# Attention's job order moved by a chunk, and transposed gate and up products in the experts

### Which function is being tuned?

```python
def cmp_block(j):                                  # per 128 queries
    sc = einsum('bqgrd,bngd->bgrqn', qb, kc) * scale - slopes * dist
    pc = masked_softmax(sc, c_end <= t)
    oc = einsum('bgrqn,bngd->bqgrd', pc, vc)
    imp = einsum('bgrqn,nj->bgqj', pc, overlap)
    top, idx = lax.top_k(where(valid, imp + where(forced, BIG, 0), -BIG), 8)
...                                                # selected and window: softmax(q k - slope * dist) v
def expert_block(args):                            # per 128 sorted rows of one expert
    tok, w, e = args
    xb = hp[tok]
    y = (silu(xb @ w_g[e]) * (xb @ w_u[e])) @ w_d[e]
    return y * w[:, None]
```

### Which lines change?

In attention the maxima, the final reduction of them ("fin"), the transposes of extra rows ("Xm") and the normalisation ("norm") take other places in the filler, and `spread` now also asks ahead of a score group: the extra rows of the group after the next score job, and the "fin" two score jobs ahead. In the experts, gate and up products take the weight matrix as the stationary operand and xT as the moving one, 128 columns each, so that silu and h come out transposed.

```diff
@@ spread
-        if x[0] == "S" and x == score_jobs(*x[1:4])[0]:
-            need = ("Xm",) + x[1:4]
+        for ahead, kind in ((1, "Xm"), (2, "fin")):
+            soon = [y for y in body[k:] if y[0] == "S"][ahead:ahead + 1]
+            if x[0] != "S" or not soon or soon[0] != score_jobs(*soon[0][1:4])[0]:
+                continue
+            need = (kind,) + soon[0][1:4]
@@ attention_order
     def probs(t):
-        return [("norm", t, 0), ("norm", t, 1), ("Xc", t, 0), ("Xc", t, 1), ("cv", t)]
+        return [("Xc", t, 0), ("Xc", t, 1), ("cv", t)]
+
+    def norms(t):
+        return [("norm", t, 0), ("norm", t, 1)]
...
     def window(t):
-        return ([("Xb", t)] + largest(t, 0, 0) + largest(t, 0, 1) + [("Xm", t, 0, 0), ("Xm", t, 0, 1)])
-    seq = first(0) + probs(0) + [("blocks", 0)] + window(0)
+        a, b = largest(t, 0, 0), largest(t, 0, 1)
+        return [("Xb", t)] + a + b[:1] + [("Xm", t, 0, 0)] + b[1:] + [("Xm", t, 0, 1)]
+    seq = first(0) + norms(0) + probs(0) + [("blocks", 0)] + window(0)
...
-        filler = []
-        rows = largest(t, 1, 0)
+        a, b = largest(t, 1, 0), max_jobs(t, 1, 1)
         if more:
-            filler += rows[:2] + first(t + 1) + rows[2:] + probs(t + 1)
+            q, c = first(t + 1)[:4], first(t + 1)[4:]
+            filler = a[:2] + q[:2] + a[2:4] + q[2:] + a[4:] + c[:1] + b[:1] + [("Xm", t, 1, 0)] + c[1:]
+            filler += b[1:4] + norms(t + 1) + b[4:] + probs(t + 1) + [("fin", t, 1, 1), ("blocks", t + 1)]
+            filler += [("Xm", t, 1, 1)] + window(t + 1)
         else:
-            filler += rows
-        filler += [("Xm", t, 1, 0)] + largest(t, 1, 1)
-        if more:
-            filler += [("blocks", t + 1)]
-        filler += [("Xm", t, 1, 1)]
-        if more:
-            filler += window(t + 1)
+            filler = a + b[:2] + [("Xm", t, 1, 0)] + b[2:] + [("fin", t, 1, 1), ("Xm", t, 1, 1)]
@@ experts, TensorE
-                        for k in range(KD):
-                            last = nc.tensor.matmul(G[:, :], xT[:, k, :], wg[par][:, k, :],
-                                                    start=(k == 0), stop=(k == KD - 1))
+                        for f in range(KF):
+                            for k in range(KD):
+                                last = nc.tensor.matmul(G[:, f, :], wg[par][:, k, ts(f, P)], xT[:, k, :],
+                                                        start=(k == 0), stop=(k == KD - 1))
                         last.then_inc(s_g, 1)
...
                         transpose_x()
+                        pe.wait_ge(s_wd[par], ep * 16 + 16)
                         pe.wait_ge(s_h, g + 2)
-                        for k in range(KF):
-                            last = nc.tensor.transpose(TH[:, k, :], h[:, ts(k, P)], K.ident[:, :])
-                        last.then_inc(s_th, 1)
-                        pe.wait_ge(s_wd[par], ep * 16 + 16)
-                        pe.wait_ge(s_hT, g + 1)
                         pe.wait_ge(s_ye, g * 2 + 2)
@@ experts, ScalarE and VectorE
-                act.wait_ge(s_th, g + 1)
-                nc.scalar.copy(hT[:, :, :], TH[:, :, :]).then_inc(s_hT, 1)
...
-                nc.vector.tensor_tensor(h[:, :], U[:, :], sg[:, :], ALU.mult).then_inc(s_h, 1)
+                nc.vector.tensor_tensor(hT[:, :, :], U[:, :, :], sg[:, :, :], ALU.mult).then_inc(s_h, 1)
```

More of the change, by code:

```diff
@@ L1707, in experts @@
         cur = sb("idx_now", [P, 1], U32)
-        sg, h, hT, y = sb("silu", [P, FF]), sb("h_rows", [P, FF]), sb("hT", [P, KF, P]), sb("y_rows", [P, D])
-        G, U = ps("G", [P, FF]), ps("U", [P, FF])
+        sg, hT, y = sb("siluT", [P, KF, P]), sb("hT", [P, KF, P]), sb("y_rows", [P, D])
+        G, U = ps("GT", [P, KF, P]), ps("UT", [P, KF, P])
         T = [ps(f"T{i}", [P, 4, P]) for i in range(2)]
-        TH = ps("TH", [P, KF, P])
         Y = [ps(f"Y{i}", [P, 512]) for i in range(2)]
@@ L1716, in experts @@
         s_g, s_u, s_sg, s_h = S("gate_psum"), S("up_psum"), S("silu"), S("h")
-        s_th, s_hT, s_dn, s_ye, s_ys = S("hT_psum"), S("hT"), S("down_psum"), S("y_rows"), S("y_stored")
+        s_dn, s_ye, s_ys = S("down_psum"), S("y_rows"), S("y_stored")
         c_x = [S(f"none{i}") for i in range(5)]
@@ L1772, in _ @@
                         pe.wait_ge(s_h, g + 1)
-                        for k in range(KD):
-                            last = nc.tensor.matmul(G[:, :], xT[:, k, :], wg[par][:, k, :],
-                                                    start=(k == 0), stop=(k == KD - 1))
+                        for f in range(KF):
+                            for k in range(KD):
+                                last = nc.tensor.matmul(G[:, f, :], wg[par][:, k, ts(f, P)], xT[:, k, :],
+                                                        start=(k == 0), stop=(k == KD - 1))
                         last.then_inc(s_g, 1)
-                        for k in range(KD):
-                            last = nc.tensor.matmul(U[:, :], xT[:, k, :], wu[par][:, k, :],
-                                                    start=(k == 0), stop=(k == KD - 1))
+                        for f in range(KF):
+                            for k in range(KD):
+                                last = nc.tensor.matmul(U[:, f, :], wu[par][:, k, ts(f, P)], xT[:, k, :],
+                                                        start=(k == 0), stop=(k == KD - 1))
                         last.then_inc(s_u, 1)
@@ L1804, in _ @@
                 act.wait_ge(s_g, g + 1)
-                nc.scalar.activation(sg[:, :], G[:, :], ACT.Silu).then_inc(s_sg, 1)
+                nc.scalar.activation(sg[:, :, :], G[:, :, :], ACT.Silu).then_inc(s_sg, 1)
                 act.wait_ge(s_tx, g * 2 + 3)
                 nc.scalar.copy(xT[:, 0:4, :], T[0][:, :, :]).then_inc(s_xT, 1)
-                act.wait_ge(s_th, g + 1)
-                nc.scalar.copy(hT[:, :, :], TH[:, :, :]).then_inc(s_hT, 1)
                 act.wait_ge(s_ys, g * 16 + 16)
@@ L1815, in _ @@
             act.wait_ge(s_ys, n * 16 + 16)
-            nc.scalar.copy(sg[:, 0:1], y[:, 0:1])
+            nc.scalar.copy(sg[:, 0, 0:1], y[:, 0:1])
         @block.vector
```

### Where does the old version spend its time?

The page is one execution under the profiler, slowest core; times in us unless marked ns, Lnnn a source line. Parts: engine busy times, 40 slices in busy tenths (PEclk is TensorE's granted clock), DMA queues, the critical chain, the costliest instruction groups (busy, mean ns, idle before and its releaser), DMA issues. The chain is left out here.

```text
span 4265.5 us, 37623 instructions
## 1 busy us (share of the span) xinstructions
PE 3868.2 (91%) x12197; PEld 1961.5 (46%) x12199; DVE 1665.7 (39%) x4259; ACT 951.4 (22%) x1831; POOL 420.5 (10%) x594
## 2 busy tenths in 40 slices
PE   6999978999999986499999999949999999998999
PEld 3555545555555553244444444434444444443444
DVE  1111125454555553877667767540000000000344
ACT  1211123443444442001101111101111111111232
POOL 1111132111121210000000000000000000000211
PEclk9999987998999998799999999969999999999999
DMA  3111115000000002211111111148635557666332
GB/s 136 49 52 44 40 41 202 6 11 6 6 11 11 11 8 106 71 34 42 50 36 43 48 46 34 41 153 328 253 135 219 185 201 280 226 220 229 106 124 93
DMA packets 171688, 419.77 MB, mean 98 GB/s; under 512 B 11701, under 2 KB 32185, under 8 KB 171608
## 3 DMA queue, kind: packets, MB, share of 16 engines
q1 hardware_dynamic: 138608, 309.87, 20.5%
q10 hardware_dynamic: 20200, 62.61, 3.8%
q0 software_dynamic: 12800, 46.27, 3.1%
HBM read 330.71 MB, written 88.01 MB: 98 GB/s over the span
## 5 line engine op out<-in xcount | busy, mean ns | idle before, releaser
L1446 DVE SCALAR_TENSOR_TENSOR d_conv_acc<-d_conv_in,d_conv_tapsT,d_conv_acc 128x128 f32<-128x128 f32 x2040 | 541.0, 345 | 0.0
L459 PE MATMUL a_Z<-w_proj,a_hT 128*128 128x512 f32 (+1 forms) x1280 | 506.8, 557 | 0.7 <-ACT a_hT L336 0.7
L1349 PE MATMUL d_G<-w_merge,d_hT 128*128 128x512 f32 x1024 | 448.9, 597 | 5.4 <-DMA d_hT<-hT_d 5.4
L1792 PE MATMUL e_Y<-w_down,e_hT 128*128 128x512 f32 x752 | 333.9, 597 | 33.9 <-issue 33.9
L459 PEld LDWEIGHTS a_Z<-w_proj,a_hT 128*128 128x128 f32 x1280 | 243.2, 191 | 253.5 <-issue 238.6
L1774 PE MATMUL e_G<-w_gate,e_xT 128*128 128x512 f32 x752 | 331.9, 594 | 0.9 <-DVE e_xT L1823 0.9
L1778 PE MATMUL e_U<-w_up,e_xT 128*128 128x512 f32 x752 | 330.4, 592 | 0.0
L1055 ACT ACTIVATE b_pT_ring<-b_X 128x512 f32<-128x512 f32 x412 | 244.7, 598 | 325.3 <-PE b_X L977 242.8
L1349 PEld LDWEIGHTS d_G<-w_merge,d_hT 128*128 128x128 f32 x1024 | 194.0, 192 | 237.9 <-issue 237.9
L992 PE MATMUL b_O<-b_pT_ring,vsel 128*65 128x512 f32 x544 | 278.9, 607 | 1.4 <-ACT b_pT_ring L1055 1.4
L1827 DVE TENSOR_TENSOR e_h_rows<-e_U,e_silu 128x512 f32<-128x512 f32 x47 | 32.5, 692 | 618.8 <-PE e_U L1778 618.8
(11 more groups left out here) (348 smaller groups left out, 4531.3 us busy)
## 6 DMA issues: line engine op xcount, KB each, us to landing
w_gate<-in_w_exp_gate SPq DMA_DIRECT2D x32, 2048.0 KB, 10.6
w_up<-in_w_exp_up SPq DMA_DIRECT2D x32, 2048.0 KB, 15.6
w_down<-in_w_exp_down SPq DMA_DIRECT2D x32, 2048.0 KB, 21.1
y_d<-e_y_rows ACTq DMA_DIRECT2D x47, 512.0 KB, 8.3
y_d<-zero_row SPq DMA_DIRECT2D x1, 16384.0 KB, 53.5
w_proj<-in_w_in SPq DMA_DIRECT2D x4, 2048.0 KB, 14.9
a_x_rows<-in_x SPq DMA_DIRECT2D x16, 512.0 KB
hT_d<-a_hT SPq DMA_DIRECT2D x16, 512.0 KB, 2.6
```

The source lines that it names most:

```text
L459: last = nc.tensor.matmul(Z[n][:, 0:m], hT[:, k, :], w[:, k, o:o + m], start=(k == 0), stop=(k == KD - 1))
L1349: last = nc.tensor.matmul(G[b][:, :], hT[:, k, :], K.wm[half][:, k, ts(b, HALF)], start=(k == 0), stop=(k == KD - 1))
L1446: ins = nc.vector.scalar_tensor_tensor(acc[:, k, :], src, cwT[:, k, t:t + 1], acc[:, k, :], ALU.mult, ALU.add)
L1792: last = nc.tensor.matmul(Y[b][:, :], hT[:, k, :], wd[par][:, k, ts(b, 512)], start=(k == 0), stop=(k == KF - 1))
```

### What were the times without the change?

| | before |
|---|---|
| median of 3 runs | 4264.14 us (4258.54 to 4264.44) |
| the profiled execution's own time | 4267.13 us |
| its span | 4265.5 us |
| TensorE busy | 3868.2 us, 91% |
| VectorE busy | 1665.7 us, 39% |
| ScalarE busy | 951.4 us, 22% |
| mean granted TensorE clock | 0.954 of full |
| experts' blocks in the trace | about 2880 to 3765 us |
| attention in the trace | about 640 to 1620 us |

### What was predicted before the run?

TensorE was taken to bound both places where the change acts. 4264 - 65 (h chain) + 10 (narrower products) - 30 (attention waits) gave about 4180 us, range 4135 to 4270 at 8 in 10.

### Did it help?

Faster: a run takes 1.6% less time than it did.

| | before | after |
|---|---|---|
| median | 4264.23 us (4258.54 to 4264.44, 4 runs) | 4193.44 us (4190.25 to 4196.0, 4 runs) |
| ratio, 95% interval | | 0.9837 [0.982, 0.9854] |
| profiled execution, its span | 4267.13 us, 4265.5 us | 4190.25 us, 4188.6 us |
| TensorE busy | 3868.2 us | 3833.3 us |
| mean granted TensorE clock | 0.954 | 0.962 |

The kernel is 70.8 us faster, 1.6%. The forecast was 4180 us.

What follows compares the result with a forecast made beforehand.

Steps and rivals of the forecast that it cites:

- The h chain in the experts, 65 us off: Experts: making h already transposed removes its transposes (30.8 us) and idle time before the down products (33.9 us), 65 us off.
- The narrower products, 10 us on: Experts' gate and up: 6,016 records of 128 columns at 0.110 to 0.117 us instead of 1,504 records; 10 us added.
- a weight load every 0.11 us: Experts' gate and up: loads keep up with narrower products, since router records with full weights took at most 0.117 us.
- The rival, 0.20 us a record and 4710 us: Experts' gate and up: records as slow as compress products, 541 us more; chance of slower by over 0.2%: 0.14.
- Attention, 30 us of waits gone: Attention: new order removes 30 us of TensorE's waits for normalised p_cmp (27.3 us), extra rows (11.2 us) and smaller waits.

### Why was the prediction right on the time and wrong on one of its mechanisms?

**The main cause of the outcome.** The kernel gained 70.8 us in two parts that add up: 38.0 us with the experts' change alone, 32.0 us with the attention's order alone. In the experts, TensorE no longer transposes h (30.8 us) nor waits behind that (33.9 us), and pays 27.6 us for narrower products. In attention, a hole (idle time of TensorE) of 2.5 to 3.3 us in each of chunks 1 to 6 had been followed by a stretch at 1.2 GHz instead of 2.4; the new order breaks the hole, and the same instructions take 29.7 us less.

**The h chain in the experts, 65 us off: right.** The forecast said that the transposes of h and the idle time behind them would go. The transposes cost 30.8 us and the idle time behind them 33.9; both are gone, the latter reads 0.0. The product of silu and up takes VectorE 0.69 us, and eight transposes of the next rows take TensorE 1.04 us meanwhile.

**The narrower products, 10 us on: right in kind, too small.** The forecast took 0.110 to 0.117 us for a record of 128 columns, 662 to 704 us in all, and used 10 us on 662.3. They took 689.9 us, 0.115 each, so 27.6 us more, 18 us beyond the forecast's term. The forecast asked whether a weight load every 0.11 us keeps up; it does. The load queue reads busy as long as the products (346.0 us of loads for the gate products), but it reads nearly as busy (624.6 us of 709.4) with a moving operand that steps 32 bytes, where each record takes twice as long, so its busy time does not tell what sets the pace. The router's records, with the same weights and 36 columns, took up to 0.117 us, no less than those with 128 columns, so fewer columns would not have made a record cheaper; what holds it there was not tried. At full clock 64 records took 7.14 us, and 16 of the old, with as many columns, 6.87 (3010.38 to 3017.25 us): 0.27 us for each product of a block, twice in 47 blocks, is 25 us.

**The rival, 0.20 us a record and 4710 us: did not come.** It rested on the compress products, which take 0.22 us with 129 columns (83 of them in 18.00 us at full clock, 600 to 618 us). With the experts' xT laid out so that the moving operand steps 32 bytes, a record took 0.233 us instead of 0.112 and the kernel 4917 us. A wide enough step more than doubles a record; the weight load does not. The Trainium skill, "SBUF — State Buffer", under its specifications, says that full bandwidth needs at least two accesses to each 16-byte line and that each cross to a new line pays a penalty. A step of 32 bytes crosses with each column, and the run agrees.

**Attention, 30 us of waits gone: the size was right by luck, the mechanism was wrong.** This is the step that failed. The forecast took the time from the waits for the normalised probabilities p_cmp (27.3 us) and for the copied extra rows (11.2 us). Over the whole stage these were 30.6 and 12.3 us, and they did go, down to 2.8 and nothing, but TensorE's idle time in attention fell by 5.8 us only, from 101.8 to 96.0. New waits took their place: 16.8 us in 18 waits that end with ScalarE's exponentials of the compressed scores, which were on no list before, 11.2 instead of 4.4 us for a selected score behind the gated output, and 12.0 instead of 7.6 us ahead of the transposes of the extra rows. What fell is busy time, by 29.7 us, with the granted clock up from 0.92 to 0.96 over the stage.

The proof is a kernel that takes no wait away. With ten useless products of TensorE put into the hole of chunks 1 to 7 of the old kernel, 16.3 us of work in all, it became 30.6 us faster, the clock stayed up, and the real work took 29.5 us less. In the trace of the kernel before, the granted clock is 0.93 from 700 to 1200 us and 1.00 from 1200 to 1550; the forecast had no term for it and did not ask what made it fall. Added up over windows of 2 us, TensorE was at half clock for 159 us of attention before and 86 us after. By the Trainium skill, "TensorE: Matmul & The Clock Gate", in its terms, the penalty is about the throttled time multiplied by one minus the clock's ratio. With a ratio of one half that is an estimate of 36.5 us for the difference of 73 us; the trace shows 29.7 us less busy time, as TensorE is idle in part of these stretches, and it decides.

**What the order gives away.** With only the normalisation moved between the maxima in the old order, and extra rows and window maxima left alone, the kernel was 49.8 us faster, against 32.0 for the whole new order. Busy time fell by the same 29.5 us; the rest is idle time, 79.4 us instead of 96.0. By the job lists nothing in the new order moves by a whole chunk: the extra rows come up to three score jobs earlier, and the maxima of the second group of selected scores begin during the group before. These moves do not help here; they cost about 18 us. Which of them brings the wait for the exponentials was not tried. Putting the normalisation of the new kernel back behind all maxima moved it to 4200.0 us, 6.6 more, within the intervals: there a score job still stood between the normalisations in nearly every chunk from the third on, the holes in chunks 1 and 2 were under 2 us, and the wait for p_cmp came to 11.6 us rather than 27.3.

The sum was 13 us too optimistic. The experts' change alone gave 38.0 us where the forecast's terms make 55, because the products cost 18 us more; attention's order alone gave 32.0 where 30 were forecast.

### What carries over to other kernels?

Read idle time and busy time of a stage apart, and put the granted clock beside them: where the same instructions take less busy time while the clock is up, the gain is the clock's. Here six holes of 2.5 to 3.3 us, 17.3 us in all, were followed by 71 us at half clock (added up over windows of 2 us), and without these the same work took 29.5 us less. Whether a hole costs by its wait or by its clock can be told with useless work in the hole: if the kernel gets faster, it was the clock. Turning a product around to save a transpose paid here with a contiguous moving operand, where a record of 128 columns takes 0.112 us at full clock against 0.107 for a quarter of a record of 512; that small difference over 6,016 records was most of the 27.6 us. With a moving operand that steps 32 bytes the kernel took 4917 us, against 4264 before the change.

### What did the runs show of the hardware that was not expected?

- TensorE idle for 2.83 us was followed by a stretch of half clock that ended about 13 us after the hole, although TensorE was fully busy for the last 7 us of it. In the kernel with the normalisation put back, holes of 1.95 and 1.82 us still cost some clock (half-clock stretches of about 7 us each), while waits of 0.90 to 1.35 us between 860 and 1130 us of the changed kernel were followed by none.
- The length of a hole alone does not decide. In the kernel before, TensorE was idle for 2.38 us up to 1509.29 us and the granted clock stayed at 1.00 until 1530 us. In the kernel with the experts' change alone, whose attention is the same, the same hole of 2.39 us ends at 1507.77 us, and the clock from 1506 to 1510 us was 0.67.
- 16.3 us of added work made the kernel 30.6 us shorter.
- A float32 record of 128 columns with 128x128 weights of its own takes 0.112 us at full clock, and 0.233 us if its moving operand steps 32 bytes.
